# Output and odd input projections of the second block made in two passes, one stream at a time

**Trace summary.** One profiled execution on the slowest core, in us unless ns is written; L12 is line 12 of the kernel. 1 busy time (PEld: TensorE's weight loads), 2 busy tenths in 40 slices (PEclk: granted clock), 3 DMA queues, 4 the chain that ended last, 5 costly groups with the idle time before them and its releaser, 6 DMA issues.

```text
span 4107.1 us, 62719 instructions
## 1 busy us (share of the span) xinstructions
PE 3774.8 (92%) x23710; PEld 3159.0 (77%) x23710; DVE 2351.7 (57%) x3653; ACT 1738.7 (42%) x2529; POOL 67.1 (2%) x32
## 2 busy tenths in 40 slices
PE   8999989999999999998778799979899999999998
PEld 8977679999987769997655699945677877676655
DVE  7565545656555545654362655522455555588887
ACT  5522334435531334433242233413244444477776
POOL 0000020000000011000000000000000000000000
PEclk9999999999999999999899899999899999999998
DMA  6421545555441445554201355512155555599996
GB/s 200 149 88 58 164 135 177 156 182 164 144 139 42 144 134 159 177 179 128 82 21 41 123 183 164 182 43 67 41 174 176 182 171 187 188 337 338 337 336 253
DMA packets 180287, 651.72 MB, mean 159 GB/s; under 512 B 20032, under 2 KB 22080, under 8 KB 179472
## 3 DMA queue, kind: packets, MB, share of 16 engines
q1 hardware_dynamic: 178992, 642.62, 48.1%
q0 software_dynamic: 1120, 6.67, 0.5%
HBM read 648.16 MB, written 1.05 MB: 158 GB/s over the span
## 4 chain that ended last, share of the span: by engine, by line
PE 83%; DVE 11%; ACT 3%; issue 2%; DMA 0%; ACTq 0%; DVEq 0%; SPq 0%; POOL 0%
PE bank L712 13%; PE bank L713 13%; PE bank L714 13%; PE bank L1068 5%; PE bank L1070 5%; PE bank L1069 5%; PE bank L346 4%; PE bank L1585 3%; PE bank L1092 3%; PE bank L1094 3%; PE bank L1093 3%; PE bank L537 1%; DVE moe_w_low L1191 1%; PE bank L397 1%; PE bank L558 1%
## 5 line engine op out<-in xcount | busy, mean ns | idle before, releaser
L1191 DVE TENSOR_TENSOR moe_w_low<-ring,moe_w_high 128x1024 fp32r<-128x1024 f32 x528 | 639.7, 1224 | 262.9 <-ACT moe_w_high L1131 254.4
L1131 ACT ACTIVATE moe_w_high<-ring 128x1024 fp32r<-128x1024 f32 x528 | 555.8, 1060 | 329.3 <-PE bank L1070 216.2
L749 DVE TENSOR_TENSOR gates_w_low<-ring,gates_w_high 128x1024 fp32r<-128x1024 f32 x244 | 319.2, 1314 | 237.5 <-ACT gates_w_high L734 237.3
L1068 PE MATMUL bank<-moe_w_high,picked_high 128*128 128x512 f32 (+4 forms) x968 | 390.1, 403 | 27.0 <-DVE moe_w_low L1191 27.0
L1070 PE MATMUL bank<-moe_w_high,picked_low 128*128 128x512 f32 (+4 forms) x968 | 383.1, 396 | 0.0
L1069 PE MATMUL bank<-moe_w_low,picked_high 128*128 128x512 f32 (+4 forms) x968 | 382.6, 395 | 0.0
L734 ACT ACTIVATE gates_w_high<-ring 128x1024 fp32r<-128x1024 f32 x244 | 256.5, 1055 | 250.6 <-PE bank L714 250.6
L712 PE MATMUL bank<-first_x_high,first_w_high 128*128 128x256 f32 x848 | 244.7, 289 | 1.3 <-DVE first_w_low L749 1.0
L713 PE MATMUL bank<-first_x_high,first_w_low 128*128 128x256 f32 x848 | 242.5, 286 | 0.0
L714 PE MATMUL bank<-first_x_low,first_w_high 128*128 128x256 f32 x848 | 242.2, 286 | 0.0
L1068 PEld LDWEIGHTS bank<-moe_w_high,picked_high 128*128 128x128 f32 (+4 forms) x968 | 164.8, 170 | 90.4 <-DVE moe_w_low L1191 32.8
(11 more groups left out here) (472 smaller groups left out, 9494.0 us busy)
## 6 DMA issues: line engine op xcount, KB each, us to landing
ring<-in_moe SPq DMA_DIRECT2D x528, 512.0 KB, 4.9
ring<-in_w_in SPq DMA_DIRECT2D x186, 512.0 KB, 3.6
ring<-in_w_ffn SPq DMA_DIRECT2D x132, 512.0 KB, 3.7
ring<-in_even_ffn SPq DMA_DIRECT2D x132, 512.0 KB, 3.7
ring<-in_mod_w SPq DMA_DIRECT2D x96, 512.0 KB, 3.6
ring<-in_w_branch SPq DMA_DIRECT2D x48, 512.0 KB, 3.6
ring<-in_w_mem SPq DMA_DIRECT2D x32, 512.0 KB, 4.2
ring<-in_even_in SPq DMA_DIRECT2D x20, 512.0 KB, 3.6
```

The source lines that it names most:

```text
L749: subtract(low[:, s % 3, :], ring[:, g % RING, :], high[:, s % 3, :], ALU.subtract)\
L1068: mm(out, xh, wh, start=i == 0, stop=False)
L1131: nc.scalar.activation(high[:, (s0 + q) % 3, :], ring[:, (g0 + q) % RING, :], ACT.Copy).then_inc(c.sem("high_ready"), 1)
L1191: tt(low[:, (s0 + q) % 3, :], ring[:, (g0 + q) % RING, :], high[:, (s0 + q) % 3, :], ALU.subtract)\
```

**Old kernel.**

| | before |
|---|---|
| time, median of 3 runs (lowest to highest) | 4117.63 us (4106.95 to 4122.87) |
| the profiled execution: its own time, its span | 4108.94 us, 4107.1 us |
| TensorE (PE) busy | 3774.8 us, 92% |
| VectorE (DVE) busy | 2351.7 us, 57% |
| ScalarE (ACT) busy | 1738.7 us, 42% |
| chain that ended last, by engine | PE 83%, DVE 11%, ACT 3%, issue 2% |
| mean granted TensorE clock | 0.962 of full speed |
| matmuls of even_out, odd_in, uq, ukv and odd_out (line 346) | 182.7 us, 16.2 us idle before them |

**Reference program.**

```python
modulate(h, shift, scale) = h * (1 + scale) + shift
# layer 0 (even): the tail of the mixer, then the FFN, for both streams
h_lat = h_lat + g1 * (mix_lat @ even_w_out);   h_ctx = h_ctx + cg1 * (mix_ctx @ even_w_out)
h_lat = h_lat + g2 * swiglu(modulate(rmsnorm(h_lat, norm2_g[0]), sh2, sc2))
h_ctx = h_ctx + cg2 * swiglu(modulate(rmsnorm(h_ctx, norm2_g[0]), csh2, csc2))
# layer 1 (odd)
z_lat = modulate(rmsnorm(h_lat, norm1_g[1]), sh1, sc1) @ odd_w_in      # 512 query | 256 key-value | 64 rope
z_ctx = modulate(rmsnorm(h_ctx, norm1_g[1]), csh1, csc1) @ odd_w_in
q     = rmsnorm(z_lat[:, :512], q_norm_g) @ w_uq                       # queries of lat only
kv    = rmsnorm(z[:, 512:768], kv_norm_g) @ w_ukv                      # keys and values of both
h_lat = h_lat + g1 * (attention(q, kv) @ odd_w_out)
h_lat = h_lat + g2 * moe_swiglu(modulate(rmsnorm(h_lat, norm2_g[1]), sh2, sc2))
```

**Change tried.**

- `even_out` is streamed twice: eight slabs with lat's 256 columns, then the same eight again with ctx's. Lat's norm for its FFN is made while ctx's products run; the FFN's first three slabs are rounded in the same stretch.
- Within each FFN's first eight periods, now unrolled, hooks make the other stream's norm: ctx's e2 in lat's FFN, lat's o1 in ctx's FFN. TensorE's part is one matmul a tile with the ones.
- `odd_in` is done as seven slabs for lat and then three for ctx (slabs 4 to 6: ctx's four query slabs are left out). Ctx's o1 and lat's cq and ckv are made between lat's slabs.
- The shift moves from VectorE to ScalarE. For the FFN, VectorE makes the low part from scaled tile, shift and high part, so the whole-stream copy and subtraction of `split_vector` go.
- TensorE waits for the clearing of banks 0 to 3 after the first two gate-up pairs instead of ahead of them; the low parts of the next FFN's first slabs are made ahead of the adds of the FFN before.
- In `odd_out`, the sum of squares of tile i is put between the slabs, three slabs behind; the router's products start tile by tile.

```diff
+def gemm_tiles(te, stream, name, ring, rhs, first, end):
+
+
+    _, g0, _, _, _ = stream.phases[name]
+    nc, c = te.c.nc, te.c
+    for i in range(first, end):
+        g = g0 + i
+        te.eng.wait_ge(c.sem(f"slab_loaded{g % RING}"), 16 * (g // RING + 1))
+        te.eng.wait_ge(*te.take((name, 0, i), bank=g % RING))
+        for k in range(KT):
+            last = nc.tensor.matmul(te.bank[:, 0:T], ring[:, g % RING, k * P:(k + 1) * P], rhs(k), start=k == 0, stop=k == KT - 1)
+        last.then_inc(c.sem(f"slab_done{g % RING}"), 1)
+
+
+def gemm_bank(rd, stream, name, i):
+
+
+    g = stream.phases[name][1] + i
+    rd.eng.wait_ge(rd.c.sem(f"slab_done{g % RING}"), g // RING + 1)
+    return rd.c.banks[g % RING]
...
     ve.eng.wait_ge(*ve.c.at("rooted", tag))
+
+
+def square_pairs(sc, tag, src, squares, ready=None):
+    for j in range(src.shape[1] // 2):
+        if ready:
+            sc.eng.wait_ge(*ready(2 * j + 1))
+        last = sc.c.nc.scalar.activation(squares[:, 2 * j:2 * j + 2, :], src[:, 2 * j:2 * j + 2, :], ACT.Square)
+    last.then_inc(*sc.count("squared", tag))
+
+
+def scaled_tiles(ve, tag, src, gain, root, out, first=0, end=KT):
+    for i in range(first, end):
+        ve.c.nc.vector.scalar_tensor_tensor(out=out[:, i, :], in0=src[:, i, :], scalar=gain[:, i:i + 1], in1=root,
+                                            op0=ALU.mult, op1=ALU.mult).then_inc(*ve.count("normed_tile", (tag, i)))
+
+
+def shifted_tiles(sc, tag, normed, shift, out, first=0, end=KT):
+
+
+    for i in range(first, end):
+        sc.eng.wait_ge(*sc.c.at("normed_tile", (tag, i)))
+        sc.c.nc.scalar.activation(out[:, i, :], normed[:, i, :], ACT.Identity, bias=shift[:, i:i + 1]).then_inc(*sc.count("shifted", (tag, i)))
+
+
+def shifted_low(ve, tag, normed, shift, high, low, first=0, end=KT):
+    for i in range(first, end):
+        ve.eng.wait_ge(*ve.c.at("shifted", (tag, i)))
+        ve.c.nc.vector.scalar_tensor_tensor(out=low[:, i, :], in0=normed[:, i, :], scalar=shift[:, i:i + 1], in1=high[:, i, :],
...
-    for b in (4, 5) if raw else range(6):
+    for b in (4, 5):
         te.eng.wait_ge(*te.take((tag, "ffn", b), bank=b))
-    if not raw:
-        te.eng.wait_ge(*c.at("hidden_ready", ("cleared", tag)))
...
     else:
         gate_up(0, 0, 4)
-        with te.eng.Fori(0, (steps - 2) // 2) as turn:
-            period(0, turn)
-            period(1, turn)
+        gate_up(2, 0, 5)
+        for b in range(4):
+            te.eng.wait_ge(*te.take((tag, "ffn", b), bank=b))
+        te.eng.wait_ge(c.sem("hidden_ready"), h0 + 1)
+        down(4, 0, 0)
+        for f in range(1, HOOKS):
+            period(f, 0)
+            hook(f)
+        with te.eng.Fori(0, (steps - 2 - HOOKS) // 2) as turn:
+            period(HOOKS, turn)
+            period(HOOKS + 1, turn)
     period(steps - 2, 0)
     te.eng.wait_ge(c.sem("hidden_ready"), h0 + steps)
     down(3 * steps - 1, 0, (steps - 1) % 2, lambda m, ins: ins.then_inc(*te.count("ffn_summed", (tag, m // 2))) if m in (1, 3, 5) else None)
...
-        for q in range(3):
-            copy_slab(q, 0)
-        period(0, 0)
-        period(1, 0)
-    n = 4 if raw else 2
+        for f in range(HOOKS):
+            period(f, 0)
+            hook(f)
+    n = 4 if raw else HOOKS
...
             stream.add(f"ffn{l}", dram["w_ffn"][l], 3 * FT, split=True)
         stream.add("even_in", dram["even_in"], 20, split=True)
-        stream.add("even_out", dram["even_out"], 8)
+        for s in range(2):
+            stream.add(f"even_out{s}", dram["even_out"], 8)
         for s in range(2):
             stream.add(f"even_ffn{s}", dram["even_ffn"], 3 * FT, split=True)
-        stream.add("odd_in", dram["odd_in"], 7)
+
+        stream.add("odd_in0", dram["odd_in"], 7)
+        stream.add("odd_in1", dram["odd_in"], 3, first=4)
         stream.add("uq", dram["w_uq"], 12, width=512)
...
             pe.wait_ge(*c.at("heads_normed", "all"))
-            gemm_tensor(te, stream, "even_out", ring, 0, lambda i: Z[:, i, :], T2)
-            norm_tensor(te, k, "e2", sq2, KT, T2)
-            for n in range(2):
-                pe.wait_ge(*c.at("split", ("e2", n)))
-                ffn_tensor(te, stream, f"even_ffn{n}", ("even", n), ffn_w, ffn_x[n], hidden, FT)
-
-            norm_tensor(te, k, "o1", sq2, KT, T2)
-            pe.wait_ge(*c.at("normed", "o1"))
-            gemm_tensor(te, stream, "odd_in", ring, 0, lambda i: hn2[:, i, :], T2)
-            norm_tensor(te, k, "cq", sq2, 4, T)
-            norm_tensor(te, k, "ckv", sq2, 2, T2)
-            pe.wait_ge(*c.at("normed", "cq"))
+            gemm_tiles(te, stream, "even_out0", ring, lambda i: Z[:, i, 0:T], 0, KT)
+            gemm_tiles(te, stream, "even_out1", ring, lambda i: Z[:, i, T:T2], 0, 1)
+            mean_tensor(te, k, ("e2", 0), sq8, KT, T, 6)
+            gemm_tiles(te, stream, "even_out1", ring, lambda i: Z[:, i, T:T2], 1, KT)
+            for n, side in enumerate((("e2", 1), ("o1", 0))):
+                pe.wait_ge(*c.at("shift_split", (("e2", n), KT - 1)))
+
+                def hook(f):
+                    if f == 2:
+                        mean_tensor(te, k, side, sq8, KT, T, 6)
+                ffn_tensor(te, stream, f"even_ffn{n}", ("even", n), ffn_w, ffn_x[n], hidden, FT, hook=hook)
+
+            pe.wait_ge(*c.at("shifted", (("o1", 0), KT - 1)))
+            odd_x = lambda first, end: gemm_tiles(te, stream, "odd_in0", ring, lambda i: hn[:, i, :], first, end)
+            odd_x(0, 2)
+            mean_tensor(te, k, ("o1", 1), sq8, KT, T, 6)
+            odd_x(2, 5)
+            mean_tensor(te, k, "cq", sq8, 4, T, 6)
+            odd_x(5, 7)
+            mean_tensor(te, k, ("ckv", 0), sq8, 2, T, 6)
+            pe.wait_ge(*c.at("shifted", (("o1", 1), KT - 1)))
+            gemm_tiles(te, stream, "odd_in1", ring, lambda i: odd_ctx[:, i, :], 0, 3)
+            mean_tensor(te, k, ("ckv", 1), sq8, 2, T, 6)
+            pe.wait_ge(*c.at("normed_tile", ("cq", 3)))
             gemm_tensor(te, stream, "uq", ring, 0, lambda i: cqn[:, i, :], T, tiles=4)
-            pe.wait_ge(*c.at("normed", "ckv"))
+            pe.wait_ge(*c.at("normed_tile", (("ckv", 1), 1)))
             gemm_tensor(te, stream, "ukv", ring, 0, lambda i: ckvn[:, i, :], T2, tiles=2)
             for j in range(2):
                 pe.wait_ge(*c.empty(("uq", 0, 11)))
...
             pe.wait_ge(*c.empty(("latent", "mixed", 15)))
-            gemm_tensor(te, stream, "odd_out", ring, 0, lambda i: QN[:, i, :], T)
-
-            norm_tensor(te, k, "o2", sq2, KT, T)
-            pe.wait_ge(*c.at("normed", "o2"))
+            gemm_tiles(te, stream, "odd_out", ring, lambda i: QN[:, i, :], 0, 3)
+            pe.wait_ge(*te.take("o2", bank=6))
+            mean_bank = te.bank
+            for i in range(KT):
+                if i + 3 < KT:
+                    gemm_tiles(te, stream, "odd_out", ring, lambda i: QN[:, i, :], i + 3, i + 4)
+                pe.wait_ge(*c.at("squared", ("last_odd", i)))
+                last = mm(mean_bank[:, 0:T], k["ones"], sq8[:, i, :], start=i == 0, stop=i == KT - 1)
+            last.then_inc(*te.filled("o2"))
             pe.wait_ge(*te.take("router"))
             ps = te.bank
             for p in range(NP2):
...
-            for n in range(2):
-                ffn_scalar(sc, stream, f"even_ffn{n}", ("even", n), ring, ffn_w[0], silu, FT)
-            act.wait_ge(*c.at("h_new", "e2"))
-            norm_scalar(sc, "o1", H, sq2, root, KT, T2)
-            gemm_read(sc, stream, "odd_in", 0, lambda i, ps: af(tile_of(Zo, i), ps[:, :], ACT.Copy))
-            act.wait_ge(*sc.last())
-            norm_scalar(sc, "cq", Zo[:, 0:4, 0:T], sq2, root, 4, T)
-            norm_scalar(sc, "ckv", Zo[:, 4:6, :], sq2, root, 2, T2)
+            shift = lambda l, n, s: mod(l, n, s)
+            side = lambda s: H[:, :, s * T:(s + 1) * T]
+            square_pairs(sc, ("e2", 0), side(0), sq8, lambda i: c.empty(("even_out0", 0, i)))
...
+            shifted_tiles(sc, ("e2", 0), hn, shift(0, 3, 0), ffn_x[0][0])
+            for q in range(3):
+                round_high(sc, stream, "even_ffn0", ring, ffn_w[0])(q, 0)
+
...
+                    mean_scalar(sc, ("e2", 1), root_mem, KT)
+                if f == 5:
+                    shifted_tiles(sc, ("e2", 1), hn, shift(0, 3, 1), ffn_x[1][0])
+            ffn_scalar(sc, stream, "even_ffn0", ("even", 0), ring, ffn_w[0], silu, FT, hook=ffn_hook)
+            for q in range(3):
+                round_high(sc, stream, "even_ffn1", ring, ffn_w[0])(q, 0)
+
+            def ffn_hook(f):
+                if f == 1:
...
+                if f == 5:
+                    shifted_tiles(sc, ("o1", 0), hn, shift(1, 0, 0), hn)
+            ffn_scalar(sc, stream, "even_ffn1", ("even", 1), ring, ffn_w[0], silu, FT, hook=ffn_hook)
+
+            def odd_read(name, first, end, at, s):
...
+                act.wait_ge(*sc.last())
+            square_pairs(sc, ("o1", 1), side(1), sq8, lambda i: c.empty((("even", 1), "ffn", i // 2)))
```

(175 more changed lines are left out.)

**After the run.** Change in run time: -2.4%.

The changed kernel takes 4019.93 us (median of 4 runs, 4011.43 to 4020.65) against 4119.1 us before: a ratio of 0.976, 95% interval 0.9748 to 0.9773, or 99.2 us less. The spans of the two profiled executions, 4107.1 and 4009.6 us, differ by 97.5 us. Untouched work ahead of the stretch lets its start drift by some us from run to run (2198.53 us before, 2202.21 us after), so only differences inside an execution are compared.

What follows compares the result with a forecast made beforehand. TensorE was taken as the limit while products run, with norms between projections leaving it waiting. Savings of 35 + 10 - 9 + 51 + 8 = 95 us gave a forecast of 4024 us, range 4008 to 4046.

Steps and rivals of the forecast that it cites:

- Even_out's two passes cost no more than one: In even_out: products in two passes cost the same as in one, 128 matmuls of 256 columns taking 55.8 us.
- lat's norm hides under ctx's products: Between even_out and lat's FFN: 28 us of products cover the norm, the 39.1 us gap becomes about 1, about 35 saved.
- The handover: Between the two FFNs: of TensorE's 6.8 us wait, about 6 us are saved.
- the clock: Counted with the wait between the FFNs: 4 us more saved, as TensorE no longer restarts at a low clock after idle times.
- the sums in the FFNs: Inside the two FFNs: the norms' sums on TensorE cost 7 us, set against the savings.
- VectorE's bursts: Inside the two FFNs: VectorE's bursts delay rounding and cost some 2 us.
- From the end of ctx's FFN to uq: Odd input projection: 34.9 us of slabs, 7 of sums and a small wait, about 42.5 instead of 93.7; 51 us saved.
- The router starts 8 us earlier: Behind odd_out: sums between slabs, about half of the 15.8 us norm stays, half the router's 7 us overlaps; about 8 saved.
- hooks starving the FFNs: In the 16 unrolled FFN periods: VectorE bursts stall TensorE 7 us each, costing 112 us, about 4135 us; slower: chance 0.02.

Runs made afterwards that it cites:

- e2: Not a run itself: each stream's norm between even_out and its FFN. Run undoing it: changed kernel with both made ahead of lat's FFN; ratio 0.9793, median 4032.36 us.

**Why the prediction was right, and what of it was not.**

The forecast was 4024 us within 4008 to 4046, and 4019.93 us were measured. The main cause of the 99.2 us is that TensorE no longer waits for the norms between the projections. From the first even_out product to the first uq product it now takes 489 us with 0.8 us of waiting and a granted clock of 1.00, where it took 580 us with 66.0 us of waiting and a mean granted clock of 0.95. Waiting makes 65.2 of these 91 us. The other 25.8 are TensorE's busy time (513.9 to 488.0 us): 13.8 for the four query slabs left out, and a remainder of 12. The remainder goes with the clock: behind its waits TensorE had run at half of it, as at the start of each FFN, where a product took 0.21 us and later 0.12. The 91 us divide as follows, by kernels in which one part at a time was undone:

| part | us |
|---|---|
| norms e2, o1, cq and ckv beside products (undone: +15.3, +13.7, +4.6) | 33.6 |
| ctx's four query slabs left out (put back: +13.8) | 13.8 |
| handover between the FFNs (put back: +6.1) | 6.1 |
| all else of the change there (all five undone together, against before): new form of the norms, lat's squares and the first roundings under products, later clearing, earlier adds | 36.4 |
| not additive (54.6 together, 53.5 one by one) | 1.1 |

- *Even_out's two passes cost no more than one, and lat's norm hides under ctx's products: 35 us.* Right: 55.5 us of products against 55.2, and 34.6 us less to the FFN's start.
- *The handover saves 6 us and the clock 4, the sums in the FFNs cost 7 and VectorE's bursts 2: about 1 us saved.* Too small, with the mechanism right: the two FFNs with the wait between them took 392.1 us and take 387.9 (193.9 + 194.0), 4.2 less. Their products alone are 190.1 us each (66 slabs x 24 products x 0.12), so 3.9 and 4.0 are left for a sum of 3.45 and all of VectorE's bursts. The bursts were the mis-sized term: they cost under 1 us in both FFNs together, not 2. The wait of 6.7 us went whole, not 6 of it. Inside the FFNs TensorE shows no wait; that this is because VectorE was busy for only 112 of 191 us and could round ahead is likely, but no run tests it.
- *From the end of ctx's FFN to uq, 93.7 us become 42.5.* Right: 41.4 us, and TensorE alone is on that chain.
- *The router starts 8 us earlier.* Right: 7.5 us. The router starts with the first normed tile, 4.9 us behind the sum; ScalarE's load of its function table, 1.28 us, is part of that. It was not foreseen: the kernel before made that load from 2920.97 on, while TensorE summed (2921.00 to 2926.33), and the changed kernel only when the sum has ended, at 2833.39.
- *The strongest way to a slower kernel: hooks starving the FFNs, 7 us a period.* It did not come: 0.8 us, ahead of lat's first product, is all that TensorE waited in the two FFNs.

What the forecast leaves out is part of the reason. It explained the whole gain, but for the slabs left out, by work of one stream standing under the other's products. With all five parts undone the stretch was still 36.4 us shorter than before: 18.3 us up to lat's FFN, 1.6 up to ctx's FFN, 13.3 up to odd_in and 3.2 up to uq. For e2 the rows tell why. Before, this stood between the last product, which ended at 2253.75, and the FFN's first at 2292.85 (squares, sum, shift, then copy and subtraction for lat and again for ctx, then clearing):

```profile
2254.81 3.62 ACT arena L408
2258.48 8.85 PE bank L397 x16
...
2277.91 4.30 DVE arena L432 x16
2282.23 1.24 DVE ffn_x_high L759
2283.49 2.30 DVE ffn_x_low L761
...
2289.48 0.48 DVE bank L953
```

With both e2 norms put back into this gap it was 20.5 us, not 39.1. Some 10 of the 18.6 us between are the form: only one stream's sum stands on the chain (3.47 us, not 8.85), and shift, copy and subtraction on VectorE (4.30 us and about 7.1) became one VectorE instruction a tile (3.17 + 3.18) with ScalarE beside it. The other 8 are again work that has left the gap: the last add and the squares (4.7 us) are done beside other work, and the clearing of banks and the first rounding (3.4 us) have moved behind the first products and under the passes.

How much the placement would give with the norms in their old form stays open, since no such kernel was run. The 33.6 us are what it gives on top of the rest.

The odd_out part (7.5 us) was read from the traces and not undone by itself.

**What to carry to other kernels.**

When one engine waits for a chain of others, price two things apart: what the chain costs once it is cut to what the next product needs (one stream, one instruction a tile, squares made as tiles appear), and what placing the rest beside products saves. Here placing the norms saved 34 us, and all else 36. The first price is not free of scheduling either: ahead of lat's FFN about 10 of 18.6 us came from shorter work, and 8 from squares, clearing and rounding that had moved out of the gap. Where a matmul's time goes by its columns, as here, halving the columns to get two passes costs next to nothing (55.5 us of products against 55.2) and opens room for a norm; it also shows which products of the second half nobody reads.

**What the runs showed of the hardware.**

TensorE's granted clock fell behind a pause of 2.6 us, but not behind every such pause. In the kernel with both o1 norms ahead of odd_in, TensorE summed at 1.00, then was idle for 2.6 us, and the second sum ran at 0.50 at first (stretch, us; busy time and instructions of PE, PEld, DVE, ACT, POOL; granted clock, DMA share, GB/s):

```profile
2652.30:2655.80 3.50, 3.46 (x17) 2.69 (x15) 1.11 (x3) 0.00 (x1) 0.00 (x0) 1.00 0.00 0
2658.40:2661.00 2.60, 2.60 (x6) 2.15 (x7) 2.60 (x8) 2.32 (x6) 0.00 (x0) 0.50 0.00 0
```

The levels are 2.4 and 1.2 GHz. The same sum took 5.32 us instead of 3.47. With all five parts undone, the two e2 sums stood 2.6 us apart as well, and the second ran at 1.00 (with the e2 norms alone undone it ran at 0.50 from 2271.30 to 2273.00):

```profile
2253.60:2257.20 3.60, 3.60 (x17) 2.83 (x15) 1.61 (x2) 0.00 (x0) 0.00 (x0) 1.00 0.60 191
2259.84:2261.50 1.66, 1.66 (x8) 1.48 (x9) 1.66 (x5) 1.38 (x4) 0.00 (x0) 1.00 0.80 326
```

So the length of the pause alone does not tell which level comes next, and these runs do not show what does.

In the Trainium skill, TensorE: Matmul & The Clock Gate, Part 1, 1.2 and 2.4 GHz are the two states of the array's clock; the trace agrees in these rows.

A table load of ScalarE took 1.28 us on the path to the router, and the root behind it began 0.01 us later. The Trainium skill, ScalarE: Activation LUTs, section "What ACT_TABLE_LOAD costs", states about 1283 ns for the load, with which the trace agrees, and about 1380 ns of drain for every switch besides. With that the trace does not agree, and the measurement decides: no such time stands between the sum's end at 2833.32, the load at 2833.39 and the root at 2834.68.
